# Staggered zero writes, later small loads and a reordered first unit at the start of a streaming encoder step

## The chip, the cores and the metric

One core of a Trainium2 chip runs the whole kernel. The metric is the device time of one execution in microseconds, the median over several runs. Engines are TensorE (PE), VectorE (DVE), ScalarE (ACT), GpSimd (POOL) and SyncE (SP); SP, ACT and POOL each have a DMA queue here, and all queues share 16 DMA engines.

## The reference

One inference step of a one-layer encoder with 512 prompt tokens and 32 sample tokens (544 in all) of width 1024, in f32:

```python
h = rms_norm(x, norm_mix)
z = h @ w_in                       # 1024 x 8208: q,k,v,r,code of the GLA branch; q,k,v of the attention; two gates
o_a = gla(...)                     # per-token causal recurrence from state_gla, then norm and silu gate
o_b = diff_attention(...)          # two softmaxes, alibi, block-causal, 1024 past frames for the sample
x = x + (sigmoid(g_a) * (o_a @ w_proj_a) + sigmoid(g_b) * (o_b @ w_proj_b)) @ w_out
x = x + hmoe(rms_norm(x))          # 16 experts, two per token, 1024 -> 512 -> 1024 SwiGLU
return rms_norm(x), new keys, values and GLA states
```

## The kernel before

Every f32 matrix product is made of three: an operand is split into a high part (its fp32r rounding, by ScalarE) and a low part (the remainder, by VectorE), and TensorE sums high x high, high x low and low x high in PSUM.

**Start.** ScalarE issues the loads of the five token tiles `x0` (four of 512 KB, one of 128 KB, L780); SP issues `g_row`, the norm's gain broadcast to 128 partitions (512 KB, L527). ScalarE squares each tile (`x_squares`), VectorE scales it (`x_rows_scaled`, needs `g_row`), TensorE transposes it into PSUM (`x_turn`), ScalarE makes `h_hi` (`x_high`) and VectorE `h_lo` (`x_low`, L1548). Tile i uses banks 4 and 5 or 6 and 7 by turns, so from the third on a transposition waits until an earlier `x_low` has emptied its banks.

**Units.** The projections run over a list of units. The first eight (qa) and the next eight (ka) each multiply a 128-column strip of a weight tile with 272 tokens: 8 chunks of 3 products, 24 matmuls. A weight tile is 256 columns of `w_in` (1 MB), so four units share one tile; the first tile's units 0 and 1 take the first 272 tokens, units 2 and 3 the others. The tiles go through a ring of two buffers (`RING = 2`): tile n is loaded when `w_lo` of tile n-2 has been made, `w_hi` of tile n is made by ScalarE when the last unit of tile n-2 is complete, and then `w_lo` by VectorE. Units rotate over PSUM banks 0 to 2, so unit u waits until the result of unit u-3 has been copied out; ScalarE copies the even ones of the first, VectorE the odd ones. Both are in-order, and in their programs `w_hi` and `w_lo` of tile 2 stand behind the copies of units 2 and 3 and ahead of those of units 4 and 5. After every unit `s_unit` goes up by one. Unit 0 waits for `w_lo` of tile 0 and for the first three `h_lo`; before unit 1 the fifth transposition is made; unit 2 waits for all five `h_lo`.

**SP.** After `g_row` it waits for `x[1]`, then issues weight tiles 0 and 1, then (at `n == RING`) `small_loads`: 18 loads of gains, biases, lambdas, the code weights, decay and router weights, many with pieces of 4 to 64 bytes. Then come weight tile 2 and the rest. The small loads are first used behind unit 8.

**GpSimd.** After its constants it writes blocks of zeros to HBM scratch rows (`zero_blocks`, 512 KB each): eight at once at the start; after it has seen the five `kend` transpositions (`s_ke_mm`), eight more of `x_rows` and eight of `y_rows`, and then it loads `S_in`, the GLA state (512 KB).

The loop over units, `x_turn`, `small_loads` and `zero_blocks` follow.

Of the kernel before, what the change touches and what calls it, by code (L numbers as in the profile page):

```python
# [15 lines left out]
KC = D // P  # L16
# [4 lines left out]
NTILE = len(TILES)  # L21
HALF = NT // 2
# [11 lines left out]
NE = NG * EG  # L34
FE = 512
CAP = 128
MORE = (NT - 1) // CAP
NOVF = 2 * NT // CAP
# [64 lines left out]
def build(nc, x_prompt, x_sample, cache_k, cache_v, state_gla, norm_mix, w_in, w_decay, b_decay, gla_norm, w_proj_a,  # L103
# [21 lines left out]
    with ctx:  # L125
# [381 lines left out]
        @block.sync  # L507
        def _(sp):
            dram = {"w_in": w_in, "w_proj_a": w_proj_a, "w_proj_b": w_proj_b, "w_out": w_out}

            def small_loads():
                with nc.allow_non_contiguous_dma("a few parameter columns"):
                    for h in range(GH):
                        sp.dma_start(g_gla[:, 2 * h:2 * h + 2], gla_norm[0].rearrange("(c p) -> p c", p=P)).then_inc(s_small, 16)
                    sp.dma_start(g_diff, diff_norm[0].rearrange("(c p) -> p c", p=P)).then_inc(s_small, 16)
                    sp.dma_start(b_dec, b_decay[0].rearrange("(c p) -> p c", p=P)).then_inc(s_small, 16)
                    sp.dma_start(g_ffn, norm_ffn[0].rearrange("(c p) -> p c", p=P)).then_inc(s_small, 16)
                    for k, l in enumerate((lambda_q1, lambda_k1, lambda_q2, lambda_k2)):
                        sp.dma_start(lamt[:, k], l.broadcast_to([P, DQ])).then_inc(s_small, 16)
                    sp.dma_start(w_code[:], w_in[0, :, C_CODE:C_CODE + RANK].rearrange("(c p) n -> p c n", p=P)).then_inc(s_wcode, 16)  # L520
                    sp.dma_start(w_dec[:], w_decay[0]).then_inc(s_wcode, 16)
                    sp.dma_start(wr[:, :, 0:NG], w_router_group[0].rearrange("(c p) n -> p c n", p=P)).then_inc(s_wcode, 16)
                    sp.dma_start(wr[:, :, NG:NG + NE], w_router_expert[0].rearrange("(c p) n -> p c n", p=P)).then_inc(s_wcode, 16)
                    sp.dma_start(br[:, 0:NG], b_router_group.broadcast_to([P, NG])).then_inc(s_wcode, 16)
                    sp.dma_start(br[:, NG:NG + NE], b_router_expert.broadcast_to([P, NE])).then_inc(s_wcode, 16)

            sp.dma_start(g_row[:], norm_mix.broadcast_to([P, D])).then_inc(s_gmix, 16)  # L527
            sp.wait_ge(s_x[1], 16)
            def load_wo(k):

                name, c0, chunks, col, width = wtiles[first_wo + k]
                src = w_out[0, P * c0:P * (c0 + chunks), col:col + width].rearrange("(c p) n -> p c n", p=P)
                sp.dma_start(raw[WO_RAW[k]][:].rearrange("p (c n) -> p c n", c=chunks), src).then_inc(s_raw[WO_RAW[k]], 16)

            first_pb = stage_tile["pb"]
            for n, (name, c0, chunks, col, width) in enumerate(wtiles[:first_wo]):
                if n == RING:
                    small_loads()
                if n == first_pb + 5:
                    sp.wait_ge(s_oblo, 6)  # L540
                if n in (first_pb + 5, first_pb + 7):
                    load_wo((n - first_pb - 5) // 2)
                if n >= RING:
                    sp.wait_ge(s_lo, n - RING + 1)
                    if wkinds[n - RING] in ("va", "ra", "vb"):
                        sp.wait_ge(s_unit, stage_units[n - RING][0] + 1)
                src = dram[name][0, P * c0:P * (c0 + chunks), col:col + width].rearrange("(c p) n -> p c n", p=P)
                sp.dma_start(piece(ring, n).rearrange("p (c n) -> p c n", c=chunks), src).then_inc(s_w[n % RING], 16)
            emptied(sp, pb[-1])
            load_wo(2)  # L550
            load_wo(3)

            def load_part(e, j, slot):

                w, n = ((w_gate, FE), (w_up, FE), (w_down, D))[j // 2]
                c = PART // n
                src = w[0, bass.ds(e, 1)].rearrange("a (c p) n -> p (a c) n", p=P)[:, c * (j % 2):c * (j % 2) + c]
                sp.dma_start(raw[slot][:].rearrange("p (c n) -> p c n", c=c), src).then_inc(s_raw[slot], 16)

            in_order = [(0, j) for j in range(4)]  # L560
            for r in range(1, NE):
                in_order += [(r, j) for j in range(4)] + [(r - 1, 4), (r - 1, 5)]
            in_order += [(NE - 1, 4), (NE - 1, 5)]
            for seq, (e, j) in enumerate(in_order):
                if seq == 4:
                    sp.wait_ge(s_unit, wo[8] + 1)
                    sp.wait_ge(s_xg[0], 16)
                elif seq == 8:
                    sp.wait_ge(s_unit, wo[9] + 1)
                elif seq >= RAW:  # L570
                    sp.wait_ge(s_part, seq - RAW + 1)
                load_part(e, j, seq % RAW)
            sp.wait_ge(s_ovi, 1)
            n_ovf = sp.value_load(ovi[0:1, 0:1], min_val=0, max_val=NOVF)
            for i in range(NOVF):
                e = sp.value_load(ovi[0:1, 1 + i:2 + i], min_val=0, max_val=NE - 1)
                with sp.If(n_ovf > i):
                    for j in range(PARTS):
                        seq = PARTS * (NE + i) + j
                        sp.wait_ge(s_part, seq - RAW + 1)  # L580
                        load_part(e, j, seq % RAW)
            for i, (t0, n) in enumerate(TILES):
                sp.wait_ge(s_fo, i + 1)
                dst = y_prompt[0, t0:t0 + n] if i < NTILE - 1 else y_sample[0]
                sp.dma_start(dst, fo[0:n, i]).then_inc(s_out[i % 2], 16)
            sp.wait_ge(s_out[0], 48)
            sp.wait_ge(s_out[1], 32)
            for i in range(2):
                sp.wait_ge(s_kst[i], 16 * ((NTILE + 1 - i) // 2))
            sp.wait_ge(s_vst, 32)  # L590
            sp.wait_ge(s_Sst, 32)
# [3 lines left out]
        def _(pool):  # L595
# [20 lines left out]
            pool.memset(keep[:, TP:TP + 1], 0.0).then_inc(s_const, 1)  # L616
            def zero_blocks(some):

                for rows, at_row in some:
                    pool.dma_start(rows[at_row:at_row + CAP].rearrange("p (a n) -> p a n", n=512), rep(zero[:], 1, D // 512)).then_inc(s_zero, 16)  # L620

            step(pool.memset(zero[:], 0.0))
            zero_blocks([(x_rows, ROWS * e) for e in range(NE // 2)])
            pool.dma_start(x_rows[NE * ROWS:NE * ROWS + 1].rearrange("o (a n) -> (o a) n", n=512), zero[0:2]).then_inc(s_zero, 16)
            pool.wait_ge(s_ke_mm, NTILE)
            zero_blocks([(x_rows, ROWS * e) for e in range(NE // 2, NE)] + [(y_rows, CAP * (NE + i)) for i in range(NOVF)])
            pool.dma_start(S_in[:], state_gla[0, 0].rearrange("h k v -> k h v")).then_inc(s_sin, 16)
            step(pool.iota(dist[:], pattern=[[-1, TP]], base=TP - P, channel_multiplier=1,
                           allow_small_or_imprecise_dtypes=True))
            pool.wait_ge(s_zero, 16 * (NE + NOVF + 1))  # L630
# [139 lines left out]
        def _(act):  # L770
# [36 lines left out]
            def x_high(i):  # L807

                t0, n = TILES[i]
                b = 4 + 2 * (i % 2)  # L810
                act.wait_ge(s_hx, i + 1)
                act.activation(h_hi[:, :, t0:t0 + n], ps[:, b:b + 2].rearrange("p b (c t) -> p (b c) t", t=P)[:, :, 0:n], ACT.Copy).then_inc(s_xhigh, 1)

# [307 lines left out]
        def _(pe):  # L1121
# [5 lines left out]
            def x_turn(i):  # L1127

                n = TILES[i][1]
                pe.wait_ge(s_h, i + 1)  # L1130
                if i >= 2:
                    pe.wait_ge(s_hT, i - 1)
                b = 4 + 2 * (i % 2)
                transposes(n, [(ps[:, b + c // 4, P * (c % 4):P * (c % 4) + n], x0[0:n, i, P * c:P * c + P]) for c in range(KC)], s_hx)

            pe.wait_ge(s_const, 1)
# [237 lines left out]
            for u, d in enumerate(units):  # L1374
                n, kind, a, b, bank = d["tile"], d["kind"], d["a"], d["b"], bank_of[u]
                if kind == "ox":
# [3 lines left out]
                    for what in hooks.get(u, []):  # L1380
                        do(*what)
                    continue
                if u == 1:
                    x_turn(NTILE - 1)
                if u == 2:
                    pe.wait_ge(s_hT, NTILE)
                if d["first"]:
                    pe.wait_ge(s_lo, n + 1)
                if u in (wo[0], wo[3]):
                    pe.wait_ge(s_elo, 2 * b + 2)  # L1390
# [33 lines left out]
                                                  (w[0][:, c], w[1][:, c]), c == 0, c == KC - 1)  # L1424
                else:
                    feats, cols = slice(P * a, P * a + P), slice(HALF * b, HALF * b + HALF)
                    for c in range(KC):
                        if kind == "pa" and d["nth"] == 0 and c % 4 == 0:
                            pe.wait_ge(s_olo, 2 * b + c // 4 + 1)
                        if kind == "pb" and d["nth"] == 0 and c == 0:  # L1430
# [94 lines left out]
        def _(dve):  # L1525
# [17 lines left out]
            def x_low(i):  # L1543

                t0, n = TILES[i]
                b = 4 + 2 * (i % 2)
                dve.wait_ge(s_xhigh, i + 1)
                dve.tensor_tensor(h_lo[:, :, t0:t0 + n], ps[:, b:b + 2].rearrange("p b (c t) -> p (b c) t", t=P)[:, :, 0:n],  # L1548
                                  h_hi[:, :, t0:t0 + n].bitcast(F32), ALU.subtract).then_inc(s_hT, 1)
# [512 lines left out]
```

## Time and profile before

| | us |
|---|---|
| runs | 1075.81, 1073.69, 1078.98 |
| median | 1075.81 |
| profiled execution | 1078.6 |
| its span, first to last instruction | 1076.8 |
| TensorE busy in the span | 998.6 (93%) |
| VectorE busy | 666.2 (62%) |
| ScalarE busy | 537.4 (50%) |
| GpSimd busy | 131.6 (12%) |

Times in the rows below count from the span's start. The chain of waits is followed back from the last instruction; a timeline row has the start, the duration, engine, line, operation and operands, and in brackets how long the engine stood idle before it and what released it. A DMA row of SP has the time of the issue alone; "to landing" is the time from issue to the last byte's signal.

### The profile page before, as it was taken

To read this page: it belongs to the slowest core of one execution; us is meant where nothing else is said; L and a number is where in the kernel's file an instruction comes from. 1 tells how busy PE (TensorE), PEld (TensorE's weight loads), DVE (VectorE), ACT (ScalarE), POOL (GpSimd) and SP (SyncE) were. 2 spreads that over 40 slices of the span, in tenths; PEclk is the share of its full clock that TensorE was granted. 3 is DMA by queue.
4 is the path that set the end of the run, shared out by engine and by line. 5 is a ranking of instruction groups with operands and counts; after the bars stand their busy time and mean duration, and the time that the engine had idled before them with its cause. 6 is when DMAs were issued, how large, how long until landed. Compare 5 with 4: busy or idle time off the path is not lost.

```text
span 1076.8 us, 16846 instructions
## 1 busy us (share of the span) xinstructions
PE 998.6 (93%) x6876; PEld 891.0 (83%) x6876; DVE 666.2 (62%) x1007; ACT 537.4 (50%) x715; POOL 131.6 (12%) x161
## 2 busy tenths in 40 slices
PE   2899999999999999999999999999999999999940
PEld 1899899999899988888988998787788888888830
DVE  4232772345223356777665666465889898988867
ACT  5123742423222235444575543233687878787732
POOL 4000000400000033333231010032000000000012
PEclk8799999999999999999999999999999999999975
DMA  9662464985453565564464281528999999999516
GB/s 312 108 87 42 78 79 79 217 272 62 89 77 73 114 137 70 79 60 66 112 197 138 59 269 35 211 100 310 413 413 412 415 413 415 413 415 412 228 60 233
DMA packets 126571, 209.15 MB, mean 194 GB/s; under 512 B 11246, under 2 KB 68590, under 8 KB 126496
## 3 DMA queue, kind: packets, MB, share of 16 engines
q1 hardware_dynamic: 110432, 149.90, 50.5%
q0 software_dynamic: 13136, 47.59, 11.6%
q10 hardware_dynamic: 2928, 10.62, 2.5%
q8 instruction: 53, 0.87, 0.3%
q14 instruction: 22, 0.18, 0.1%
HBM read 174.92 MB, written 33.17 MB: 193 GB/s over the span
## 4 chain that ended last, share of the span: by engine, by line
PE 82%; DVE 6%; DMA 5%; ACT 4%; issue 3%; ACTq 0%; POOL 0%; SPq 0%; DVEq 0%; POOLq 0%
PE ps L1144 23%; PE ps L1146 22%; PE ps L1145 22%; PE ps L1124 5%; DMA ring<-in_w_in_dram 2%; PE ps L1302 2%; PE ps L1316 2%; DVE x L2031 1%; ACT w_hi L789 1%; PE ps L1278 1%; PE ps L1262 1%; PE ps L1417 1%; PE ps L1214 1%; PE ps L1277 1%; DMA xg<-x_rows 1%
## 5 line engine op out<-in xcount | busy, mean ns | idle before, releaser
L1785 DVE TENSOR_TENSOR e_lo<-raw,e_hi 128x2048 fp32r<-128x2048 f32 x96 | 219.4, 2287 | 32.2 <-ACT e_hi L969 31.8
L969 ACT ACTIVATE e_hi<-raw 128x2048 fp32r<-128x2048 f32 x96 | 184.1, 1918 | 55.6 <-PE ps L1146 44.0
L1144 PE MATMUL ps<-h_hi,w_hi 128*128 128x272 f32 x640 | 191.2, 299 | 12.5 <-DVE w_lo L1559 8.7
L1146 PE MATMUL ps<-h_hi,w_lo 128*128 128x272 f32 x640 | 186.4, 291 | 0.0
L1145 PE MATMUL ps<-h_lo,w_hi 128*128 128x272 f32 x640 | 186.1, 291 | 0.0
L1144 PEld LDWEIGHTS ps<-h_hi,w_hi 128*128 128x128 f32 x640 | 122.6, 192 | 13.9 <-issue 9.6
L789 ACT ACTIVATE w_hi<-ring 128x1024 fp32r<-128x1024 f32 (+1 forms) x56 | 79.6, 1422 | 98.5 <-PE ps L1146 70.7
L1572 DVE TENSOR_TENSOR w_lo<-ring,w_hi 128x2048 fp32r<-128x2048 f32 (+1 forms) x40 | 72.4, 1811 | 85.1 <-ACT w_hi L789 85.1
L1145 PEld LDWEIGHTS ps<-h_lo,w_hi 128*128 128x128 f32 x640 | 122.8, 192 | 0.2
L1146 PEld LDWEIGHTS ps<-h_hi,w_lo 128*128 128x128 f32 x640 | 122.3, 191 | 0.0
L1144 PE MATMUL ps<-w_hi,h_hi 128*128 128x256 f32 x384 | 110.1, 287 | 2.4 <-DVE va L1856 2.4
L1145 PE MATMUL ps<-w_lo,h_hi 128*128 128x256 f32 x384 | 109.2, 284 | 0.0
L1146 PE MATMUL ps<-w_hi,h_lo 128*128 128x256 f32 x384 | 108.5, 283 | 0.0
L1144 PE MATMUL ps<-e_hi,x_hi 128*128 128x512 f32 x256 | 103.4, 404 | 0.3 <-DVE x_lo L1959 0.3
L1146 PE MATMUL ps<-e_hi,x_lo 128*128 128x512 f32 x256 | 100.8, 394 | 0.0
L1145 PE MATMUL ps<-e_lo,x_hi 128*128 128x512 f32 x256 | 100.6, 393 | 0.0
L1144 PEld LDWEIGHTS ps<-w_hi,h_hi 128*128 128x128 f32 x384 | 73.0, 190 | 6.1 <-DVE va L1856 2.9
L1146 PEld LDWEIGHTS ps<-w_hi,h_lo 128*128 128x128 f32 x384 | 73.4, 191 | 0.0
L1145 PEld LDWEIGHTS ps<-w_lo,h_hi 128*128 128x128 f32 x384 | 72.8, 190 | 0.0
L1146 PEld LDWEIGHTS ps<-e_hi,x_lo 128*128 128x128 f32 x256 | 48.5, 189 | 10.7
L1144 PEld LDWEIGHTS ps<-e_hi,x_hi 128*128 128x128 f32 x256 | 48.5, 190 | 10.5 <-DVE x_lo L1959 0.4
L1145 PEld LDWEIGHTS ps<-e_lo,x_hi 128*128 128x128 f32 x256 | 48.5, 189 | 8.9
(397 smaller groups left out, 1965.6 us busy)
## 6 DMA issues: line engine op xcount, KB each, us to landing
raw<-in_w_gate_dram SPq DMA_DIRECT2D x32, 1024.0 KB, 13.7
raw<-in_w_up_dram SPq DMA_DIRECT2D x32, 1024.0 KB, 12.7
raw<-in_w_down_dram SPq DMA_DIRECT2D x32, 1024.0 KB, 13.6
ring<-in_w_in_dram SPq DMA_DIRECT2D x24, 1024.0 KB, 10.2
x_rows<-zero POOLq DMA_DIRECT2D x16, 512.0 KB, 13.1
ring<-in_w_in_dram SPq DMA_DIRECT2D x16, 512.0 KB, 8.6
y_rows<-yo ACTq DMA_DIRECT2D x16, 512.0 KB, 6.7
xg<-x_rows POOLq DMA_DIRECT2D x15, 512.0 KB, 6.8
```

The lines of the kernel that those rows point to most:

```text
L789: act.activation(piece(w_hi, n), piece(ring, n), ACT.Copy).then_inc(s_hi, 1)
L969: act.activation(e_hi[buf][:], raw[slot][:], ACT.Copy).then_inc(s_ehi, 1)
L1124: last = pe.transpose(out, src, ident[0:ident_n, 0:ident_n])
L1144: pe.matmul(out, left[0], right[0], start=first, stop=False)
L1145: pe.matmul(out, left[0], right[1], start=False, stop=False)
L1146: return pe.matmul(out, left[1], right[0], start=False, stop=final)
L1214: last = pe.matmul(ps[0:n, 5 + i % 2, 0:NG + NE], x2T[:, c, 0:n], wr[:, c], start=c == 0, stop=c == KC - 1)
L1262: last = pe.matmul(ps[:, 3 + 4 * (h // 2), DV * (h % 2):DV * (h % 2) + DV], kend[0:n, i, h], va[0:n, i, DV * h:DV * h + DV], start=True, s ...
L1302: last = pe.matmul(ps[:, 3 + a, 0:w], qbT[r, h, P * q:P * q + P], kbT[r, h, 0:w], start=True, stop=True)
L1316: last = pe.matmul(ps[:, 6 + h % 2, DVB * q:DVB * q + DVB], pT[:, k % 2, P * c:P * c + P], vb[:, c, DVB * h:DVB * h + DVB], start=c == 0, ...
L1572: dve.tensor_tensor(piece(w_lo, n), piece(ring, n), piece(w_hi, n).bitcast(F32), ALU.subtract).then_inc(s_lo, 1)
L1785: dve.tensor_tensor(e_lo[slot][:], raw[slot][:], e_hi[buf][:].bitcast(F32), ALU.subtract).then_inc(s_elo, 1)
```

## The change

SP waits for `x[0]` before `g_row` and no longer for `x[1]` before the weights. The small loads wait until weight tile 1 has landed (`s_w[1]`). GpSimd writes no block of zeros at the start but the 4 KB one; when four units are done it loads `S_in`, and then it writes one block after each unit from the fifth to the twenty-eighth. The third token tile's transposition moves to banks 2 and 3, and the waits follow. Unit 0 waits for `w_hi` alone, does its 16 products with the high part of the weights, waits for `w_lo` and does the eight with the low part. The fifth transposition moves into unit 1, ahead of its chunk 6.

```diff
+            sp.wait_ge(s_x[0], 16)
             sp.dma_start(g_row[:], norm_mix.broadcast_to([P, D])).then_inc(s_gmix, 16)
-            sp.wait_ge(s_x[1], 16)
...
                 if n == RING:
+                    sp.wait_ge(s_w[1], 16)
                     small_loads()
...
-                for rows, at_row in some:
+                for k, (rows, at_row) in enumerate(some):
+                    pool.wait_ge(s_unit, 5 + k)
                     pool.dma_start(rows[at_row:at_row + CAP].rearrange("p (a n) -> p a n", n=512), rep(zero[:], 1, D // 512)).then_inc(s_zero, 16)
 
             step(pool.memset(zero[:], 0.0))
-            zero_blocks([(x_rows, ROWS * e) for e in range(NE // 2)])
             pool.dma_start(x_rows[NE * ROWS:NE * ROWS + 1].rearrange("o (a n) -> (o a) n", n=512), zero[0:2]).then_inc(s_zero, 16)
+            pool.wait_ge(s_unit, 4)
+            pool.dma_start(S_in[:], state_gla[0, 0].rearrange("h k v -> k h v")).then_inc(s_sin, 16)
+            zero_blocks([(x_rows, ROWS * e) for e in range(NE)] + [(y_rows, CAP * (NE + i)) for i in range(NOVF)])
             pool.wait_ge(s_ke_mm, NTILE)
-            zero_blocks([(x_rows, ROWS * e) for e in range(NE // 2, NE)] + [(y_rows, CAP * (NE + i)) for i in range(NOVF)])
-            pool.dma_start(S_in[:], state_gla[0, 0].rearrange("h k v -> k h v")).then_inc(s_sin, 16)
...
-                b = 4 + 2 * (i % 2)
+                b = (4, 6, 2, 4, 6)[i]
...
                 pe.wait_ge(s_h, i + 1)
-                if i >= 2:
-                    pe.wait_ge(s_hT, i - 1)
-                b = 4 + 2 * (i % 2)
+                if i >= 3:
+                    pe.wait_ge(s_hT, i - 2)
+                b = (4, 6, 2, 4, 6)[i]
...
-                if u == 1:
-                    x_turn(NTILE - 1)
                 if u == 2:
                     pe.wait_ge(s_hT, NTILE)
-                if d["first"]:
+                if u == 0:
+                    pe.wait_ge(s_hi, 1)
+                elif d["first"]:
                     pe.wait_ge(s_lo, n + 1)
...
-                    for c in range(KC):
+                    if u == 0:
+                        for c in range(KC):
+                            pe.matmul(ps[:, bank, 0:HALF], w[0][:, c, feats], x[0][:, c, cols], start=c == 0, stop=False)
+                            pe.matmul(ps[:, bank, 0:HALF], w[0][:, c, feats], x[1][:, c, cols], start=False, stop=False)
+                        pe.wait_ge(s_lo, 1)
+                        for c in range(KC):
+                            last = pe.matmul(ps[:, bank, 0:HALF], w[1][:, c, feats], x[0][:, c, cols], start=False, stop=c == KC - 1)
+                    for c in range(KC if u else 0):
+                        if u == 1 and c == 6:
+                            x_turn(NTILE - 1)
```

## Rows read from the trace of the kernel before

**Rows 1.** The page, the chain that ended last, by engine.

```profile
PE 82%; DVE 6%; DMA 5%; ACT 4%; issue 3%; ACTq 0%; POOL 0%; SPq 0%; DVEq 0%; POOLq 0%
```

**Rows 2.** Windows: stretch, length; PE, PEld, DVE, ACT, POOL busy (instructions); clock, DMA, GB/s.

```profile
0.00:60.00 60.00, 35.34 (x232) 34.19 (x233) 20.40 (x22) 19.49 (x29) 11.35 (x26) 0.86 0.78 197
60.00:300.00 240.00, 237.56 (x1877) 223.11 (x1877) 110.07 (x172) 93.52 (x156) 15.19 (x29) 0.99 0.57 111
```

**Rows 3.** Timeline of TensorE: first products of unit 0 and of unit 2.

```profile
26.66 0.57 PE L1144 MATMUL ps<-h_hi,w_hi 128*128 128x272 f32 x1 [8.68 <-DVE w_lo L1559]
...
39.53 0.59 PE L1144 MATMUL ps<-h_hi,w_hi 128*128 128x272 f32 x1 [3.77 <-DVE h_lo L1548]
```

**Rows 4.** Timeline of ScalarE: first square, weight tiles 1 to 3, copy of unit 4.

```profile
6.54 1.06 ACT L804 ACTIVATE sq<-x 128x1024 f32<-128x1024 f32 x1 [1.53 <-DMA x<-in_x_prompt_dram]
...
34.90 1.91 ACT L789 ACTIVATE w_hi<-ring 128x2048 fp32r<-128x2048 f32 x1 [8.45 <-DMA ring<-in_w_in_dram]
...
52.48 1.92 ACT L789 ACTIVATE w_hi<-ring 128x2048 fp32r<-128x2048 f32 x1 [6.87 <-DMA ring<-in_w_in_dram]
54.30 0.38 ACT L1020 ACTIVATE fmA<-ps 128x272 f32<-128x272 f32 x1
...
60.34 1.92 ACT L789 ACTIVATE w_hi<-ring 128x2048 fp32r<-128x2048 f32 x1 [2.67 <-PE ps L1146]
```

**Rows 5.** Landings: tiles 0, 1; tiles 2, 3; issued 56.7, 64.6, 193.0; `g_row`.

```profile
DMA to landing us min/median/max: 14.6/20.7/26.8
...
DMA to landing us min/median/max: 9.7/11.3/12.8
...
DMA to landing us min/median/max: 8.5/8.5/8.5
...
DMA to landing us min/median/max: 13.6/13.6/13.6
...
DMA to landing us min/median/max: 22.9/22.9/22.9
...
DMA to landing us min/median/max: 5.5/5.5/5.5
```

**Rows 6.** Timeline of GpSimd: the two groups of zero blocks.

```profile
6.55 5.96 POOL L620 DMA_DIRECT2D x_rows<-zero  x8 [0.31 <-POOL zero L622]
...
196.71 5.71 POOL L620 DMA_DIRECT2D x_rows<-zero  x8 [183.65 <-PE ps L1124]
```

**Rows 7.** Windows, columns as in group 2, for TensorE's clock.

```profile
18.00:20.00 2.00, 0.00 (x0) 0.00 (x0) 0.00 (x0) 0.00 (x0) 0.00 (x0) 1.00 1.02 386
...
20.90:22.00 1.10, 0.00 (x0) 0.00 (x0) 0.00 (x0) 0.00 (x0) 0.00 (x0) 0.52 1.03 410
...
39.50:44.00 4.50, 4.47 (x20) 4.47 (x20) 0.32 (x1) 0.00 (x0) 0.00 (x0) 0.50 0.40 32
...
46.00:60.00 14.00, 14.00 (x114) 14.00 (x113) 3.08 (x3) 2.59 (x3) 0.00 (x0) 1.00 0.69 152
```

**Rows 8.** Timeline of VectorE: first scaling, last two early `h_lo`, a `w_lo`.

```profile
8.32 1.29 DVE L1541 SCALAR_TENSOR_TENSOR x<-x,stat,g_row 128x1024 f32<-128x1024 f32 x1
...
15.55 2.35 DVE L1548 TENSOR_TENSOR h_lo<-ps,h_hi 128x1024 fp32r<-128x1024 f32 x2
...
54.42 2.29 DVE L1572 TENSOR_TENSOR w_lo<-ring,w_hi 128x2048 fp32r<-128x2048 f32 x1 [5.77 <-ACT w_hi L789]
```

**Rows 9.** Timeline of SP's issues: first and later small loads, then weight tile 2.

```profile
9.36 19.61 SPq L514 DMA_DIRECT2D small<-in_gla_norm_dram  x4
...
32.45 1.10 SPq L517 DMA_DIRECT2D small<-in_norm_ffn_dram  x1
...
35.04 0.43 SPq L519 DMA_DIRECT2D lamt<-in_lambda_k_dram  x1
...
39.82 2.41 SPq L524 DMA_DIRECT2D br<-in_b_router_group_dram  x1
...
42.75 14.36 SPq L548 DMA_DIRECT2D ring<-in_w_in_dram  x3
```

More of the change, by code:

```diff
@@ L1545, in x_low @@
                 t0, n = TILES[i]
-                b = 4 + 2 * (i % 2)
+                b = (4, 6, 2, 4, 6)[i]
                 dve.wait_ge(s_xhigh, i + 1)
```

## Prediction

> **What bounds the kernel now.** I read the chain of waits first: TensorE holds 82% of it, DMA 5% [rows 1]. A change that removes no matmul can therefore only win idle time or slow-clock time of TensorE. The table of stretches says where such time is: in the first 60 us TensorE is busy for 35.3 us, in the next 240 us for 237.6 us [rows 2]. So of the 16,846 instructions only the start is in question, and everything behind 60 us should simply move by what the start gains or loses. Its timeline places two holes: 8.68 us up to 26.66, for the first `w_lo`, and 3.77 us up to 39.53, for the last `h_lo` [rows 3]. Both lie under a weight load: ScalarE waits 8.45 us for the second one and begins on it at 34.90 [rows 4]. The first two loads of 1 MB, issued at 7.7 and 8.1, land 14.6 and 26.8 us later; the third and fourth, issued together at 42.7 and 43.2, land after 9.7 and 12.8 us [rows 5]. GpSimd had started eight writes of 512 KB of zeros at 6.55 [rows 6], and these are what the first two share the DMA engines with. The holes cost a second time in the clock: it is at its upper level (2.4 GHz) at 18 to 20, at the lower one (1.2 GHz) from 20.9, and again at 39.5 to 44.0 [rows 7]. In that last stretch 20 matmuls take 4.5 us (0.225 each), at the upper level 114 take 14 us (0.123, some records missing; I use 0.125). A unit of 24 is 3.0 us at one and 5.4 at the other.
>
> **The reference point.** The third weight tile (units 8 to 11) begins when the second is used up; ScalarE's `w_hi` behind unit 7 starts at 60.34 [rows 4]. So unit 8 starts at 60.3 us now. I work out when it starts after the change; the difference is the gain. Behind unit 8 each tile's load has 12 us of units to hide in and is issued a tile ahead.
>
> **g_row behind x.** SP now waits for `x[0]` before it issues `g_row`, and the two weight loads no longer wait for `x[1]`. `x[0]` was squared at 6.54 with `g_row` beside it [rows 4]. Without that neighbour I take 5.3 (estimate; at worst 6.5). `g_row` took 5.5 us to land [rows 5], so it is there at 10.9 (8 if it has the engines nearly alone), where it was there by 8.3. VectorE then has its serial run of four scalings and three `h_lo`, from 8.32 to 17.90 [rows 8], 9.6 us. New end 20.5, 2.6 us later than now. The freed wait of the third transposition (its own banks 2 and 3) moves nothing, because VectorE, not TensorE, is the serial engine here; bank 2 is not needed until unit 2, which waits for all `h_lo` anyway. This loss is covered as long as the weights are later still, and they are: the first needs ScalarE's 1.9 us on top of its landing.
>
> **First weight loads without zeros.** Issued at about 5.8 and 6.2. The nearest row is the undisturbed pair, 9.7 and 12.8 us [rows 5]; the rest of x and `g_row` in the same engines add about 1.5 us (estimate from 512 KB landing in 5.5). First at 17.0, second at 20.5. Ends: one alone has landed in 8.5 and in 13.6 us, so the second lies between 18.5 and, if nothing improved, 33.0.
>
> **Low part last in unit 0.** Unit 0 waits for the high part (17.3 + 1.9 = 19.2) and for the third `h_lo` (20.5), then has 16 products that need no `w_lo`. At the upper clock that is 2.0 us, to 22.5; `w_lo` takes VectorE 2.29 us [rows 8], 20.5 to 22.8. The eight low products end at 23.8. Saved against waiting: about 2 us. TensorE's last transposition ends near 19, a gap of about 1.5 us; the clock is still up 2 us after the last transposition (17.98) and down 2.9 us after it [rows 3, 7], so I take the upper level. If it fell, unit 0 costs 2.1 us more. Unit 1 with the fifth transposition inside takes 3.6 us, to 27.4. VectorE has the fifth scaling (1.4), the fourth `h_lo` (1.2), the second `w_lo` (2.3) and the last `h_lo` (0.4) to do from 22.8, to 28.1. There unit 2 starts, against 39.53 [rows 3]. Five units at 3.02 us: unit 7 would start at 43.2 and unit 8 at 46.2. That is the gain if nothing else is late: 60.3 - 46.2 = **14.1 us**.
>
> **What is late next: small loads, now behind the second weight tile.** The third weight load stands in SP's program behind 18 small loads, and these now begin when the second tile has landed (20.5), not at 9.4. Their issue took 9.36 to 42.75, 33.4 us, of which the four `g_gla` took 19.6 [rows 9]. That part I read as the queue being full of weights: three of the four were issued while the second weight load was still draining, and once it had landed (34.9) the last ten loads took from 35.04 to 42.75, 7.7 us. So the new cost T lies between 7.7 (18 at the 0.43 us of an unhindered one) and 33.4. Just before, the 1,024 pieces of `g_ffn` took 1.10, and the last but one took 2.41 with loads of 1,024 pieces ahead of it [rows 9]. I take 12 us: 7.7 for the last ten, 4.3 for the first eight. The third weight load is issued at 32.5. It lands 9.7 us later by the nearest row; `S_in` (512 KB, at unit 3's end, 34.1) and one block of zeros share with it, 1.2 us. L2 = **43.4**.
>
> ScalarE and VectorE are in-order, and both have this tile queued ahead of the results of units 4 and 5: in the trace `w_hi` runs at 52.48 and the copy of unit 4, which was complete at 51.3 (60.3 less three units), only at 54.30 [rows 4]. Unit 7 needs unit 4's bank. It cannot start before L2 + 1.9 + 0.4 = 45.7, where 43.2 was possible: TensorE stands for 2.5 us. Unit 8 starts at 48.8 (`w_lo` is there at 47.7). Gain 60.3 - 48.8 = 11.5 us.
>
> A page of the Trainium skill gives loads a better price: DMA: Bandwidth & Descriptors, section Bandwidth, has 6.15 us of engine time for 1 MB. By it, as an estimate, the three loads would be about 3, 6 and 6 us shorter, and the full 14.1 would come. The trace speaks for the slower price: 8.5 us for one alone is its best.
>
> **Zero blocks one by one, and S_in.** GpSimd waits at `s_unit` 4, then 5 to 28, all reached well before the `kend` transpositions it waited for, so what is queued behind them (`dist`, then stores) is not delayed. The old burst at 196.7 [rows 6] goes. It wins nothing: the load issued at 193.0 landed after 22.9 us in it [rows 5] and no wait of TensorE is charged to it. New is 512 KB of writes per unit beside the loads of tiles 3 to 8. Each load has about 23 us from issue to the point where it stops TensorE, so 13.6 may grow by 9. I cost it at nothing, with 0 to 5 us as ends.
>
> **Sum.** 1078.6 (span 1076.8) - 11.5 = 1067.1 for an execution like the profiled one. That one is 0.26% above the median, 1075.81, of runs from 1073.69 to 1078.98; against the median: **1064.3 us**.
>
> **Rivals.**
> (A) The queue is quicker. If L2 is under 40.9 no unit waits for it and the whole 14.1 us come: 1061.7. For it: T of 8 is what 0.43 us each would give. Against it: the 2.41 us row. Chance 0.20. It is also where the price for loads of the Trainium skill leads (above).
> (B) The queue is slower: the weights at the start stay slow after all (the second at 25), or T is 17. Every microsecond goes one to one to unit 7, and a stand of over 3 us also brings the lower clock, up to 2.4 us. L2 of 48 to 51: gain 7 to 1.5 us, 1069 to 1074. For it: the second load landed 12.6 us behind the first though issued 0.4 behind it [rows 5], when most of the zeros should have been through. Chance 0.17.
> (C) Slower than before: the 19.6 us of `g_gla` are their own price. Then T stays 33.4, behind 20.5: issue at 53.9, L2 = 63.6, unit 8 at 69.0, 8.7 us later than now, 1084.5. It turns into a loss from T = 24 on. For it: the long issues stand in the trace. Against it: they were in flight with the weights, and `g_ffn`, with four times the pieces of one of them, took 1.10 [rows 9]. The Trainium skill, DMA: Bandwidth & Descriptors, section Bandwidth, holds that transfers under 64 KB are dominated by their descriptors; its sentence would support (C) if the pieces set T, and no row here shows `g_gla` alone. Chance 0.05.
> (D) The change doesn't do what it says: blocks written during the units slow each weight load past its 23 us. Only a load over 22.9 us would do it, and one at 170 GB/s of zeros beside it sees less than the burst gave. Price 3 to 6 us back, 1067 to 1071. Chance 0.06.
> Forecast: 0.52, with its own range 1062 to 1068.
>
> **Range and chances.** (A) and the forecast and the better half of (B) and (D) give 1059.5 to 1072.5, with some 1.5 us for the spread of runs. About 0.5% (5.4 us) is what a measurement can tell from no change. Faster by more: forecast, (A), (D) and a third of (B), 0.83. Within: most of (B), 0.12. Slower: (C), 0.05.
>
> **What would show it.** TensorE's first matmul of unit 0 near 20 at the upper clock, unit 2 near 28, unit 8 near 49; no 1.2 GHz stretch from 20 to 60. The small loads' issue should span 12 us from about 20.5, the third weight load land near 43, and TensorE's one new wait be about 2.5 us ahead of unit 7, on ScalarE's copy. Wrong would be: a span of small loads over 20 us; a second weight tile landing after 25; waits of TensorE on `w_lo` between 60 and 130; or a first unit that waits for `h_lo` past 22.

## The result, and the profile after

The changed kernel takes 1073.87 us (median of 20 runs, 1071.34 to 1077.61) where the kernel before, beside it, takes 1077.18 (20 runs): ratio 0.9972, 95% interval 0.9964 to 0.998. It is faster, by 3.3 us. The forecast gain was 11.5 us, to 1064.3; the measured time lies 1.4 us above the end of the range, 1072.5. The forecast counted from 1075.81; from there a gain of 3.3 us would give 1072.5, the very end of the range, so the miss is read from the gain, which is under a third of the forecast one. The profiled execution has a span of 1072.8 us against 1076.8.

All of the difference is in the first 60 us, as before. The windows of the changed kernel (columns as in [rows 2], to which the first and the last line answer):

```profile
0.00:60.00 60.00, 37.88 (x262) 36.45 (x263) 22.37 (x24) 21.70 (x32) 9.37 (x24) 0.94 0.74 176
...
60.00:300.00 240.00, 237.37 (x1876) 222.92 (x1875) 109.43 (x172) 91.12 (x154) 16.21 (x32) 0.99 0.60 118
```

TensorE's busy time up to 60 us rose by only 2.5 us, and part of it is slow time again. Its timeline shows the start of units 2 and 7 (the first answers to the second line of [rows 3]):

```profile
28.78 0.39 PE L1146 MATMUL ps<-h_hi,w_hi 128*128 128x272 f32 x1 [0.80 <-DVE h_lo L1559]
...
51.21 0.59 PE L1146 MATMUL ps<-h_hi,w_hi 128*128 128x272 f32 x1 [7.11 <-ACT fmA L1022]
```

Unit 2 starts 10.75 us earlier than before (39.53). Then comes a new wait of 7.11 us ahead of unit 7, for ScalarE's copy of unit 4. The windows of that wait and of what follows it:

```profile
44.10:51.20 7.10, 0.00 (x1) 0.00 (x0) 0.29 (x1) 2.23 (x3) 0.68 (x1) 0.83 0.98 336
51.20:55.00 3.80, 3.79 (x16) 3.79 (x17) 2.35 (x2) 0.25 (x1) 0.00 (x0) 0.50 0.45 130
```

TensorE comes back at the lower clock: 16 matmuls in 3.8 us. ScalarE's timeline, which answers to [rows 4], says what it was waiting for, and when unit 7 was complete:

```profile
24.15 1.92 ACT L791 ACTIVATE w_hi<-ring 128x2048 fp32r<-128x2048 f32 x1 [1.36 <-DMA ring<-in_w_in_dram]
...
48.97 1.91 ACT L791 ACTIVATE w_hi<-ring 128x2048 fp32r<-128x2048 f32 x1 [16.48 <-DMA ring<-in_w_in_dram]
50.78 0.67 ACT L1022 ACTIVATE fmA<-ps 128x272 f32<-128x272 f32 x2
56.52 1.92 ACT L791 ACTIVATE w_hi<-ring 128x2048 fp32r<-128x2048 f32 x1 [5.08 <-PE ps L1148]
```

The third weight tile landed at 48.97. Unit 8 starts at 56.5 against 60.34, 3.8 us earlier, and that is what is left at the end. The chain of waits that leads up to it names the whole path (start, duration, what; only the longest pieces):

```profile
5.57 18.56 DMA ring<-in_w_in_dram
31.98 3.43 SPq L523
35.45 1.45 SPq L524
37.42 11.52 DMA ring<-in_w_in_dram
48.97 1.91 ACT w_hi L791
```

SP's timeline, which answers to [rows 9], has the small loads between. Here and in the kernel before they are 17 loads, not 18 as the description and the expectations say:

```profile
24.15 1.91 SPq L514 DMA_DIRECT2D small<-in_gla_norm_dram  x4
...
28.99 0.43 SPq L519 DMA_DIRECT2D lamt<-in_lambda_k_dram  x1
...
36.94 0.43 SPq L525 DMA_DIRECT2D br<-in_b_router_expert_dram  x1
37.42 109.92 SPq L549 DMA_DIRECT2D ring<-in_w_in_dram  x9
```

The landings of tiles 0 and 1, issued near 5.0 and 5.6, and of tiles 2 and 3, which answer to the first two lines of [rows 5]:

```profile
DMA to landing us min/median/max: 9.2/13.9/18.6
...
DMA to landing us min/median/max: 11.5/14.1/16.7
```

### The profile page after: what moved, and what is told of

Read it like the earlier page. It is cut to its first block, busy times and chain, and to the rows that moved or that the text cites. A ratio compares the mean times of both kernels' runs of the same rounds, so it can differ in the third digit from the quotient of the medians.

```text
span 1072.8 us, 16845 instructions
## 1 busy us (share of the span) xinstructions
PE 998.0 (93%) x6876; PEld 890.5 (83%) x6876; DVE 666.6 (62%) x1007; ACT 537.2 (50%) x715; POOL 130.8 (12%) x161
## 4 chain that ended last, share of the span: by engine, by line
PE 80%; DMA 6%; DVE 6%; ACT 4%; issue 3%; SPq 1%; POOL 0%; ACTq 0%; POOLq 0%; DVEq 0%
PE ps L1146 22%; PE ps L1148 22%; PE ps L1147 22%; PE ps L1126 5%; DMA ring<-in_w_in_dram 3%; PE ps L1304 2%; PE ps L1318 2%; DMA x_rows<-h,slot_i 1%; ACT w_hi L791 1%; DVE x L2042 1%; PE ps L1280 1%; PE ps L1264 1%; PE ps L1419 1%; PE ps L1279 1%; PE ps L1216 1%
## 5 line engine op out<-in xcount | busy, mean ns | idle before, releaser
L1146 PE MATMUL ps<-h_hi,w_hi 128*128 128x272 f32 x632 | 187.7, 297 | 7.9 <-ACT fmA L1022 7.1
L1148 PE MATMUL ps<-h_hi,w_lo 128*128 128x272 f32 x632 | 183.1, 290 | 0.0
L1147 PE MATMUL ps<-h_lo,w_hi 128*128 128x272 f32 x632 | 182.7, 289 | 0.0
L1146 PEld LDWEIGHTS ps<-h_hi,w_hi 128*128 128x128 f32 x632 | 120.0, 190 | 9.4 <-ACT fmA L1022 7.3
L1147 PEld LDWEIGHTS ps<-h_lo,w_hi 128*128 128x128 f32 x632 | 120.0, 190 | 0.2
L1148 PEld LDWEIGHTS ps<-h_hi,w_lo 128*128 128x128 f32 x632 | 119.6, 189 | 0.0
L1146 PEld LDWEIGHTS ps<-e_hi,x_hi 128*128 128x128 f32 x256 | 48.8, 191 | 10.2 <-issue 0.2
L1147 PEld LDWEIGHTS ps<-e_lo,x_hi 128*128 128x128 f32 x256 | 48.8, 191 | 8.9
```

Of the source, the lines that this page charges most:

```text
L1146: pe.matmul(out, left[0], right[0], start=first, stop=False)
L1147: pe.matmul(out, left[0], right[1], start=False, stop=False)
L1148: return pe.matmul(out, left[1], right[0], start=False, stop=final)
```

## The experiments

Each is an edit of the changed kernel, unless it says otherwise. Ratios are against the kernel before, measured beside it; the changed kernel has 0.9972 (0.9964 to 0.998).

### The changed kernel again

> The changed kernel once more, beside the next three on one chip. Both theories: about 0.3% under the kernel before, third weight tile landing near 49.

1074.03 us, ratio 0.9968 (0.9955 to 0.9981). Third tile at 49.48, TensorE's wait ahead of unit 7 is 6.0 us. The reading above repeats.

### Without the wait for the second tile

```diff
                 if n == RING:
-                    sp.wait_ge(s_w[1], 16)
                     small_loads()
```

> The changed kernel without the wait for the second weight tile ahead of the small loads; they stand directly behind it in SP's queue, as before the change. Theory (the wait costs): their issue begins near 7 us, is held up by the full queue, but most of it is over soon after the second tile has landed at 24; in the kernel before, the third tile was issued 7.9 us after the second had landed, which gives 32 here against 37.4; the third tile lands 5.4 us earlier and 5 to 7 us are won (one to one, and less time at the lower clock). Rival (the small pieces get in the way of the second tile, which is what the wait is to prevent): the second tile lands some us later than 24 and the time is within 2 us of the changed kernel's or above it.

1067.93 us, ratio 0.9906 (0.9889 to 0.9922). SP's and ScalarE's timelines:

```profile
7.12 10.59 SPq L514 DMA_DIRECT2D small<-in_gla_norm_dram  x4
...
33.59 23.97 SPq L548 DMA_DIRECT2D ring<-in_w_in_dram  x4
```

```profile
24.98 1.91 ACT L790 ACTIVATE w_hi<-ring 128x2048 fp32r<-128x2048 f32 x1 [2.40 <-DMA ring<-in_w_in_dram]
...
43.73 1.92 ACT L790 ACTIVATE w_hi<-ring 128x2048 fp32r<-128x2048 f32 x1 [8.89 <-DMA ring<-in_w_in_dram]
```

The second tile lands 0.8 us later than with the wait, the third is issued 3.8 us and lands 5.2 us earlier, and TensorE's wait ahead of unit 7 is gone from its list (in this execution part of unit 2 ran at the lower clock: 0.72 between 30 and 36 us). This one line of the change costs 6 to 7 of the 10 us that the rest brings. The rival fell: behind the second tile in the same queue, the small pieces do it next to no harm.

### Small loads behind the third tile

```diff
-                if n == RING:
-                    sp.wait_ge(s_w[1], 16)
+                if n == RING + 1:
                     small_loads()
```

> The changed kernel with the 18 small loads issued behind weight tile 2 (the third) instead of ahead of it, without a wait of their own. Theory (SP's program order): the third tile was late only because it stood behind 13 us of small loads which themselves waited for the second tile. Now it is issued when the first w_lo is done, near 22.8 us, and lands before unit 3 is complete (35.2); TensorE has no wait of 7 us ahead of unit 7, the clock stays at its upper level, unit 8 starts near 47 instead of 56.5, and the time falls by 9 to 10 us against the changed kernel, to about 1064. Rival (the DMA engines are full in that stretch with zeros, GLA state and weights, whatever the order): the third tile still lands after 44, the wait stays over 3 us and less than 4 us are won.

1069.16 us, ratio 0.992 (0.9904 to 0.9937): 5 us under the changed kernel, not 9 to 10. ScalarE's timeline:

```profile
37.18 1.92 ACT L790 ACTIVATE w_hi<-ring 128x2048 fp32r<-128x2048 f32 x1 [2.67 <-PE ps L1147]
...
58.54 1.91 ACT L790 ACTIVATE w_hi<-ring 128x2048 fp32r<-128x2048 f32 x1 [11.95 <-DMA ring<-in_w_in_dram]
```

The third tile is no longer waited for, which is what the theory said. But now the fourth stands behind the same small loads: it is issued at 44.47, lands at 58.54, and TensorE waits 2.6 us for the copy behind it. The stall moved one tile on. My expectation had not carried the order through to the next tile.

### The zero blocks as before the change

```diff
-                for k, (rows, at_row) in enumerate(some):
-                    pool.wait_ge(s_unit, 5 + k)
+                for rows, at_row in some:
...
+            zero_blocks([(x_rows, ROWS * e) for e in range(NE // 2)])
             pool.dma_start(x_rows[NE * ROWS:NE * ROWS + 1].rearrange("o (a n) -> (o a) n", n=512), zero[0:2]).then_inc(s_zero, 16)
-            pool.wait_ge(s_unit, 4)
-            pool.dma_start(S_in[:], state_gla[0, 0].rearrange("h k v -> k h v")).then_inc(s_sin, 16)
-            zero_blocks([(x_rows, ROWS * e) for e in range(NE)] + [(y_rows, CAP * (NE + i)) for i in range(NOVF)])
             pool.wait_ge(s_ke_mm, NTILE)
+            zero_blocks([(x_rows, ROWS * e) for e in range(NE // 2, NE)] + [(y_rows, CAP * (NE + i)) for i in range(NOVF)])
+            pool.dma_start(S_in[:], state_gla[0, 0].rearrange("h k v -> k h v")).then_inc(s_sin, 16)
```

> The changed kernel with the zero blocks and the GLA state where they were before the change (eight blocks at once at the start, the rest after the kend transpositions). Theory (the zeros held up the first two weight tiles): they land near 21 and 34 as before instead of 18 and 24; the small loads then begin at 34 and the third tile lands near 58: unit 8 starts some 9 us later than in the changed kernel and the kernel is slower than the one before by about 5 us (1082). Rival (the second tile is slow for another reason): it still lands before 27 and the time is within 3 us of the changed kernel's.

1081.27 us, ratio 1.003 (1.0016 to 1.0043): slower than the kernel before, by 3 to 4 us. The first two tiles' landings and ScalarE's wait for the second and the third:

```profile
DMA to landing us min/median/max: 19.0/23.9/28.8
```

```profile
34.65 1.91 ACT L790 ACTIVATE w_hi<-ring 128x2048 fp32r<-128x2048 f32 x1 [6.80 <-DMA ring<-in_w_in_dram]
...
57.73 1.91 ACT L790 ACTIVATE w_hi<-ring 128x2048 fp32r<-128x2048 f32 x1 [12.66 <-DMA ring<-in_w_in_dram]
```

The zeros are what held the second tile until 34.7; writing them later is worth 6 to 7 us here, the whole of the change's gain and more. (`S_in` moved with them, but neither kernel loads it before the second tile has landed: the changed one issues it at 35.4.)

### Zero blocks from unit 9 on

```diff
-            pool.wait_ge(s_unit, 4)
+            pool.wait_ge(s_unit, 8)
...
-                    pool.wait_ge(s_unit, 5 + k)
+                    pool.wait_ge(s_unit, 9 + k)
```

> The changed kernel with the GLA state loaded when eight units are done and the zero blocks behind units 9 to 32, so that no zeros are written while the third tile is under way. Theory Q (SP's queue sets the third tile, with sharing as a small part): it is issued at 37.4 as before and lands after 9.7 us like the pair of the kernel before, near 47 instead of 49; TensorE's wait ahead of unit 7 shrinks from 7.1 to about 5; 2 us are won. Rival S (sharing with zeros is the main cause of the late third tile): it lands under 44 and over 5 us are won.

1073.04 us, ratio 0.996 (0.9946 to 0.9973): not to be told from the changed kernel. With no zeros near it the third tile was issued at 36.09 and landed 12.7 us later:

```profile
48.80 1.91 ACT L791 ACTIVATE w_hi<-ring 128x2048 fp32r<-128x2048 f32 x1 [16.44 <-DMA ring<-in_w_in_dram]
```

So the zeros beside it (rival S) are not what makes it late. Nor did the 9.7 us of my theory hold. Over the runs this landing took 8.9 to 12.7 us, and 15.1 in one below, with and without zeros beside it; what sets it stays open.

### Unit 0 in the old order

```diff
-                if u == 0:
-                    pe.wait_ge(s_hi, 1)
-                elif d["first"]:
+                if d["first"]:
...
-                    if u == 0:
-                        for c in range(KC):
-                            pe.matmul(ps[:, bank, 0:HALF], w[0][:, c, feats], x[0][:, c, cols], start=c == 0, stop=False)
...
-                    for c in range(KC if u else 0):
+                    for c in range(KC):
```

> The changed kernel with unit 0 as before the change (waits for w_lo of the first tile, three products per chunk), all else changed. Unit 0 starts 2 us later. Theory (the third tile sets unit 7): these 2 us are taken from TensorE's wait ahead of unit 7, which shrinks from 7.1 to about 5, and the time is that of the changed kernel within 0.5 us. Rival (the order of unit 0 is what won the 3 us): the time is 2 us higher.

1071.14 us, ratio 0.9948 (0.9928 to 0.9969); the interval overlaps that of the changed kernel. TensorE waits 3.46 us for `w_lo` and starts unit 0 at 23.59 instead of 20.66, then waits 2.11 us ahead of unit 7:

```profile
23.59 0.56 PE L1146 MATMUL ps<-h_hi,w_hi 128*128 128x272 f32 x1 [3.46 <-DVE w_lo L1561]
...
49.59 0.39 PE L1146 MATMUL ps<-h_hi,w_hi 128*128 128x272 f32 x1 [2.11 <-ACT fmA L1022]
```

So the new order is worth nothing while the third tile sets unit 7. The rival (it won the 3 us) fell. That this run was even faster goes with a third tile that landed at 47.35; I can't say why it did. The same edit without the wait for the second tile:

> The kernel without the wait ahead of the small loads, zero blocks as in the change, and unit 0 in the old order (waits for w_lo). Theory: with the third tile no longer late, what counts is when unit 2 can start; the last h_lo stands behind the second tile's w_lo (near 29), and units 0 and 1 in the old order end near 22.9 + 6.6 = 29.5 if the clock stays up, so 0.5 us is lost; if the wait of 3.5 us for w_lo brings the lower clock, as in the run with the old order, 2.5 us more: 1068 to 1071. Rival: reordering is worth its full 2 us even with the clock up, 1070, and in no case is it faster.

1070.02 us, ratio 0.993 (0.9914 to 0.9945), against 0.9906 for the new order: 2 to 3 us more, with intervals that overlap a little. Between 24 and 30 us the granted clock was 0.76. The kernel with the new order, no wait and zero blocks from unit 9 on (below), measured beside this one, took 1066.53 to 1068.03 us, this one 1068.51 to 1071.39; the later zeros by themselves changed nothing that could be measured. So the order most likely pays once nothing later hides it.

### Where the second tile is read from

```diff
+                col = 512 if n == 1 else col
                 src = dram[name][0, P * c0:P * (c0 + chunks), col:col + width].rearrange("(c p) n -> p c n", p=P)
```

> The changed kernel, but weight tile 1 is read from the columns of weight tile 2 (column 512 on instead of 256 on), same size and piece length; so units 4 to 7 compute with wrong weights. In the traces the tiles 1, 5, 9 and 13 took 13.6 to 15 us alone where others took 8.5 to 9.9. Theory P (the place of the columns in memory makes tile 1 slow): it lands near 19 instead of 24.2, the small loads and the third tile move up by as much, and about 5 us are won, plus up to 2 of lower clock. Rival T (it is slow because it is among the first reads of the weights, or stands behind another load): it still lands near 24 and the time stays.

1069.08 us, ratio 0.9929 (0.9913 to 0.9944), 5 us under the changed kernel beside it. The second tile was there at 21.2, not at 19 as theory P had it, and the first landed later than in the changed kernel. In this kernel and the next two, units 4 to 7 do not have their own weights, so only the times are read. Two more, with 1280 (tile 5's columns) and 1024 (tile 4's) in the place of 512:

> The changed kernel with weight tile 1 read from the columns of tile 5 (1280 on), so units 4 to 7 have wrong weights. Tile 5 took 13.6 us alone in the kernel before. Theory P (the place in memory): the landings of the first two loads are as in the changed kernel, 9 and 18.6 us after issue, and so is the span (near 1073). Rival (any columns but the neighbouring ones are quicker): the second lands after about 16.

> The changed kernel with weight tile 1 read from the columns of tile 4 (1024 on), which took 8.5 us alone in the kernel before; units 4 to 7 have wrong weights. Theory P: the second load lands about 16 us after its issue, as with the columns of tile 2, and the span is 3 to 5 us under that of the changed kernel. Rival (the second load is slow wherever it reads): 18.6 us.

Landings of the first two tiles with the columns of tile 2, of tile 5 and of tile 4:

```profile
DMA to landing us min/median/max: 13.5/14.6/15.8
```

```profile
DMA to landing us min/median/max: 9.7/13.8/17.8
```

```profile
DMA to landing us min/median/max: 11.9/13.0/14.2
```

The columns of tile 5 behave like the second tile's own (18.6); those of tiles 2 and 4 land 2.8 and 4.4 us sooner. Spans: 1073.6 us with tile 5's columns, as expected, and 1063.9 with tile 4's, where 3 to 5 us under the changed kernel's 1072.8 were expected; each of these two is one run. In the run with tile 5's columns the third tile took 15.1 us. That the columns read make the second tile slow is shown, as far as one trace for each place can show it (read from its own columns it landed 17.8 to 19.4 us after issue in every run with no zeros beside it and nothing on GpSimd's queue); why they do is not.

### The small loads on GpSimd's queue

```diff
-                if n == RING:
-                    sp.wait_ge(s_w[1], 16)
-                    small_loads()
...
             step(pool.memset(zero[:], 0.0))
+            small_loads()
```

`small_loads` now issues with `pool.dma_start`; zero blocks from unit 9 on, as above.

> The 18 small loads leave SP's queue: GpSimd issues them after its zero memset, near 6.5 us; zero blocks behind units 9 to 32. Theory (SP's program order): the third tile is issued when the first w_lo is made, near 22.8, lands before unit 3 is complete near 35, and unit 8 starts near 47.5 instead of 49.5, so 2 us less than the base beside it. Rival (the small pieces' own price): GpSimd needs longer for the pieces than SP, they share the engines with x, g_row and the first two tiles, the second tile lands after 27 and the kernel is slower than the base by 2 us or more.

1072.22 us, ratio 0.9955 (0.994 to 0.9969). Landings of the first two tiles, and TensorE's wait for the last `h_lo`:

```profile
DMA to landing us min/median/max: 10.1/16.3/22.5
```

```profile
32.54 0.60 PE L1144 MATMUL ps<-h_hi,w_hi 128*128 128x272 f32 x1 [4.87 <-DVE h_lo L1557]
```

The second tile came 3.9 us later than in the changed kernel, and the time is 4.8 us above that of the kernel without the wait and with zeros from unit 9, measured beside it. So the rival came true here: from another queue the small pieces ran beside the second tile and it landed later; behind it in the same queue they did not hold it up. With the same loads on GpSimd, but only when the second tile has landed (`pool.wait_ge(s_w[1], 16)` ahead of them):

> The 18 small loads are issued by GpSimd when the second weight tile has landed, SP goes on to the third tile at once, zero blocks behind units 9 to 32. Theory (order on SP's queue): the third tile is issued near 23, no longer beside slow second-tile traffic but beside the small pieces, and lands by 37; unit 7 waits for nothing, unit 8 starts near 47.5 and the time is about 2 us under that of the kernel without the wait: 1065. Rival (the pieces slow whatever runs beside them): the third tile lands after 41 and the time is no better than 1067.5.

1068.19 us, ratio 0.99 (0.988 to 0.992). The third tile, issued at 22.9, landed 8.9 us later, the shortest of all runs, though the small pieces were issued beside it from 25.3 on: the rival, that they slow whatever is beside them, fell for this tile. No unit waits for it (`w_hi` at 37.53, released by TensorE), as the theory had it, but unit 2 started at 29.64 behind a second tile that landed at 25.0, and in the stretch of 30 to 36 us the clock was 0.73:

```profile
29.64 0.42 PE L1145 MATMUL ps<-h_hi,w_hi 128*128 128x272 f32 x1 [1.67 <-DVE h_lo L1558]
```

```profile
30.00:36.00 6.00, 6.00 (x38) 6.00 (x37) 0.00 (x0) 0.40 (x1) 6.00 (x10) 0.73 0.97 128
```

Unit 8 starts at 49.6, not 47.5, and nothing is won over the kernel without the wait.

### Both edits of SP and GpSimd, and g_row

No wait for the second tile, and zero blocks from unit 9 on:

> Both at once: no wait for the second weight tile ahead of the small loads, and zero blocks behind units 9 to 32. Theory Q: with the third tile issued near 33.6 and alone with the fourth, it lands near 42.5 and the fourth near 46; no unit waits for either; the time equals that of the kernel without the wait (0.9906 of before) within 1 us, since that one had no wait of TensorE left to win. Rival S: another 3 us are won.

1065.47 us, ratio 0.9897 (0.9883 to 0.9912), the fastest of the study. The second tile landed at 24.02, as in the run with the wait and the same zeros, so the small loads behind it cost it nothing here. Once more, beside three of the other runs:

> The kernel without the wait and with zero blocks behind units 9 to 32 once more, as the base of the next three on the same chip: about 0.990 of the kernel before.

1067.43 us, ratio 0.9908 (0.9894 to 0.9921). It beats both kernels, and is not to be told from the one without the wait alone (0.9906). The third tile is not quite out of the way: TensorE still waits 0.6 us in the first run and 1.4 in the second ahead of unit 7. On this base, `g_row` first again:

```diff
-            sp.wait_ge(s_x[0], 16)
             sp.dma_start(g_row[:], norm_mix.broadcast_to([P, D])).then_inc(s_gmix, 16)
+            sp.wait_ge(s_x[0], 16)
```

> The base with g_row issued at once again, and the wait for x[0] behind it, ahead of the weights. It lands near 6.4 instead of 10.8, and unit 0 can start near 18 instead of 20.2. Theory: the second weight tile lands at 24 or a little later as before and the last h_lo stands behind its w_lo, so unit 2 still starts near 28.7 and the time is that of the base within 1 us: the late g_row costs nothing. Rival: the two to three us that the first unit starts earlier come through to the end.

1069.33 us, ratio 0.9928 (0.9913 to 0.9943): 1.9 us above the base, where within 1 was expected, with intervals that overlap. Unit 0 starts at 17.90 instead of 21.11, and unit 2 no sooner:

```profile
17.90 0.39 PE L1430 MATMUL ps<-h_hi,w_hi 128*128 128x272 f32 x1 [1.17 <-DVE h_lo L1558]
...
29.41 0.60 PE L1145 MATMUL ps<-h_hi,w_hi 128*128 128x272 f32 x1 [4.22 <-DVE h_lo L1558]
```

The 3.2 us become a wait of 4.22 us instead of 0.83, and unit 2 begins at the lower clock (0.65 of the upper one between 30 and 36 us). The late `g_row` costs nothing: what unit 2 waits for, through the last `h_lo`, is the second tile.

## Why the prediction was right and where it was wrong

**Only the start counts: right.** From 60 to 300 us TensorE is busy 237.37 us of 240 against 237.56, and the span differs by 4.0 where unit 8 moved by 3.8.

**g_row behind x: the price right, the reason wrong.** It landed at 10.9, and unit 0 started at 20.66 against 20.5 forecast. I wrote that the loss is covered because the first weights are later still. They were not: the first tile had landed near 14.2, and its `w_hi`, which stands behind `x_high` in ScalarE's program, ran only from 18.6; unit 0 was held by that order and by `h_lo`. What covers the loss is the second tile, through unit 2; the run with `g_row` first shows it.

**Unit 0 and unit 2: right.** At the upper clock, and unit 2 at 28.78 against 28.1. But in the sum the low part last is worth nothing, since unit 7 waits for something else; my text put it on the path only for the case without that wait, which is how it came out.

**The mechanism that eats the gain: right. What failed is the size of its first term.** I had named SP's chain (second tile, small loads, third tile), the copy of unit 4 behind `w_hi`, and the stand ahead of unit 7. Forecast was unit 8 at 48.8; it came at 56.5. The 7.7 us between are:

| term | forecast | measured | us |
|---|---|---|---|
| second tile lands | 20.5 | 24.15 | 3.65 |
| small loads, T | 12.0 | 13.3 | 1.3 |
| third tile, issue to landing | 10.9 | 11.5 | 0.6 |
| lower clock after the stand | not in the sum | 16 matmuls in 3.8 us, and more | about 2 |

The step that failed is the first, the landing of the second weight tile: forecast 20.5, measured 24.15. It is also the only one of the upper three that is off in every run: with its own columns and the zeros out of the way this tile landed at 24.0 to 25.2 wherever SP issued the small loads, while T was 11.6 to 13.3 us in the runs that keep the wait, and the third tile's 8.9 to 12.7 us (and 15.1 once) lie on both sides of the 10.9 forecast. I sized the landing of the first pair by that of tiles 2 and 3 (9.7 and 12.8 us). The trace of before had a nearer row: tile 5 took 13.6 us alone where tile 4 took 8.5 [rows 5], and I used this only as the end of a range. The second tile belongs with tile 5. The experiment on the columns bears this out: 12.8 + 1.5 us of the forecast is 14.3 from issue to landing, and read from tile 4's columns the second tile landed after 14.2, read from its own after 18.6. The terms are one chain: each microsecond went straight to unit 7, and after a stand of 7.1 us TensorE came back at the lower clock. Rival (B), which I gave 0.17, describes this very case (the second tile at 25); its price of 1.5 to 7 us of gain holds the measured 3.3. The range took in only its better half, so its end was drawn too near.

**Small loads held up by a full queue: right.** With 17 of them, nine and not ten from 35.04 on in the kernel before, the lower end of T was 7.3 us and not 7.7, which changes nothing. The four `g_gla` took 1.91 us in all once they stood behind a landed tile, against 19.61 [rows 9]. Rival (C) fell.

**What the prediction did not ask.** It took the added wait `s_w[1]` as given and priced what stood behind it, but did not price the kernel without it. By its own reading (long issues are a full queue, and cost nothing by themselves) the wait protects nothing. The second tile landed 0 to 0.8 us later without it, and without it the time is 1067.9 us, and the gain 9 to 10 us.

**Zeros one by one: right.** But for 0.5 us at a `w_lo`, no wait of TensorE is charged to a weight load after unit 8, the old burst's removal wins nothing, and moving them past unit 9 changes nothing that can be measured. The Trainium skill's price for 1 MB (DMA: Bandwidth & Descriptors, section Bandwidth, 6.15 us) would have led to rival (A), and (A) fell. It counts the engines' time alone; from issue to landing no load of 1 MB of `w_in` in the two traces took less than 8.4 us. But the prediction is wrong that 8.5 us is the best of the trace: loads of 1 MB of the experts' weights, in pieces of 2 KB, landed 5.5 us after issue, before and after the change.

## What to carry to other kernels

Small loads behind a large one in the same queue cost it almost nothing (0 to 0.8 us here). A wait for the large one ahead of them cost 6 to 7 us, and the same loads from another queue beside it 3.9 us at the second tile, though none at the third; and whatever the next large load stands behind is on its path, so write out when each of the next two or three tiles is issued, not only the next. Size a load by the trace's landings of loads that read the same kind of place, not by their bytes alone. When a hole at the start is closed, the gain ends at the next tile of the ring, and a stand there of some 7 us costs the clock as well.

## What was not expected of the hardware

Loads of 1 MB with the same shape and the same 1 KB pieces out of the same tensor land after 8.5 or 13.6 us alone, and as the second of the first pair after 14.2 to 18.6 us, by which columns they read. The order is regular: in the kernel before, the tiles 5, 9, 13, 17 and 21 took 13.6 to 15.0 us, and the others from tile 4 on 8.5 to 10.2, but for three beside the burst of zeros (13.4 to 22.9). In the changed kernel the DMA engines are fully busy (share 1.01) between 15 and 20 us and move 75 GB/s, with little but the second weight tile in flight:

```profile
15.00:20.00 5.00, 3.75 (x21) 3.12 (x19) 4.49 (x5) 4.85 (x7) 0.00 (x0) 1.00 1.01 75
```

The granted clock also fell where TensorE had stood for less than 2 us at a time. After waits of 1.0 to 1.8 us ahead of unit 2 it was 0.72 to 0.79 between 30 and 36 us, in five runs (with the small loads on GpSimd behind the second tile, 1.67 us and 0.73, as shown above). After 0.8 us there, in the changed kernel and in the second run of the fastest one, it was 1.0. The wait alone does not decide it: a wait of 1.2 us ahead of unit 0 left the clock up in most runs, and in one (zero blocks from unit 9 on) it was 0.57 between 20 and 24 us. What decides this was not tried. In the second run of the changed kernel the lower clock there cost nothing at the end, since unit 7 waited for the third tile all the same.
